# TensorE's first expert written out ahead of the expert loop, with the list, dispatch and bias products inside it

## The edit

Weights of the second expert (list entry 1 is always expert 1) are loaded without the list. The first gather's rows come from a product of three columns of `bring`, made as soon as the places are known, with the rest of expert 0's dispatch made later. The last normed rows go to DRAM before two of ACT's gate copies. PE's first piece is written out in `first_work`, which holds the products of the list, of dispatches 1 and 2 and of the biases; DVE adds these from PSUM (banks 3 and 4 in turn) without a copy by ACT, and `xe`'s second half for piece 0 is made in the middle of the list work. PE's loop starts at piece 1, with the branch for two groups first. POOL makes two subtractions of the gates around the first gather, and the load of `gfin` comes after the loads of expert 1.

```diff
-    return x % TT, x // TT, x % TT
+    return x % TT, x // TT, 3 + x % 2
...
-            for part in (3, 4):
-                pool.wait_ge(t.s_split, part - 2)
-                if part > 3:
-                    pool.wait_ge(t.s_left, 1)
-                pool.tensor_tensor(t.gexp[:, :, :], (t.gate if part == 3 else t.gexp)[:, :, :], t.bring[:, :, :, part], ALU.subtract).then_inc(t.s_left, 1)
...
-            for j in range(TT - 1):
+            for j in range(TT):
                 normed(j)
             act.wait_ge(t.s_gate, 1)
             act.activation(t.bring[:, :, :, 3], t.gate[:, :, :], ACT.Copy).then_inc(t.s_split, 1)
             act.wait_ge(t.s_route, 5)
-            act.activation(t.gT[:, :], bank[5][:, P:2 * P], ACT.Copy).then_inc(t.s_gT, 1)
-            normed(TT - 1)
...
-            pe.transpose(bank[5][:, P:2 * P], t.gate[:, :, :].rearrange("p a n -> p (a n)"), ident).then_inc(t.s_route, 1)
-            keep_running(pe, t, 3)
-            pe.wait_ge(t.s_gT, 1)
-            for x in range(TT):
-                gated_bias(pe, t, x)
-            keep_running(pe, t, 3)
+            pe.transpose(bank[3][:, 0:P], t.gate[:, :, :].rearrange("p a n -> p (a n)"), ident).then_inc(t.s_route, 1)
+            keep_running(pe, t, 2)
...
+            dve.wait_ge(t.s_tok, TT)
             step.link(dve.tensor_scalar(t.tie[:, :, :], t.sel[:, :, :], -UNROUTED, UNROUTED, ALU.mult, ALU.add))
             step.link(dve.tensor_tensor(t.place[:, :, :], halves(bank[6][:, 0:TT * E], E), t.tie[:, :, :], ALU.add))
+            moe["first found"](dve)
...
+            moe["first named"](dve)
...
+            dve.scalar_tensor_tensor(t.bring[:, :, :, 6], t.rank[:, :, :], 1.0, t.late[:, :, :], ALU.subtract, ALU.add).then_inc(t.s_ranked, 1)
...
+        for q in range(PAIRS):
+            sp.wait_ge(t.s_w1used, q + 1)
+            sp.dma_start(t.w1[:, 2 * q:2 * q + 2, :], t.d_w1[1, q]).then_inc(t.s_w1[q], 16)
+        for q in range(2):
+            sp.wait_ge(t.s_w2used, q + 1)
+            sp.dma_start(t.w2[:, 2 * q:2 * q + 2, :, :], t.d_w2[1, q]).then_inc(t.s_w2[q], 16)
         sp.wait_ge(t.s_lists, 1)
         n = piece_count(sp)
         last = sp.value_load(t.lists[0:1, P + 1:P + 2], min_val=E - 1, max_val=E + MORE - 1)
         sp.dma_start(t.gfin[:, :], t.d_gfin.partition_broadcast(P)).then_inc(t.s_fin, 16)
-        with sp.Fori(1, n) as i:
+        with sp.Fori(2, n) as i:
...
         pool.memset(t.xg[:, :], 0.0).then_inc(t.s_blank, 1)
+        gate_rest(3)
         pool.wait_ge(t.s_blank, 2)
         pool.wait_ge(t.s_u2out, 16 * TT)
         pool.wait_ge(t.s_gidx, 1)
         gather()
-        pool.wait_ge(t.s_lists, 1)
-        n = piece_count(pool)
+        gate_rest(4)
         pool.wait_ge(t.s_gidx, 2)
         pool.wait_ge(t.s_xt, 2)
         gather()
+        pool.wait_ge(t.s_lists, 1)
+        n = piece_count(pool)
...
-        for x in range(2 * TT):
-            act.wait_ge(t.s_bias, x + 1)
-            act.activation(t.kept[x], bank[bias_part(x)[2]][:, :], ACT.Copy).then_inc(t.s_kept, 1)
         turn(0)
-        act.wait_ge(t.s_acc, 2)
...
+        def list_rows():
+            pe.wait_ge(t.s_list, 1)
+            for c in range(LIST):
+                mm = pe.matmul(bank[7][0:1, c * P:(c + 1) * P], t.listcol[:, c:c + 1], ident, start=True, stop=True)
+            mm.then_inc(t.s_listrow, 1)
+            pe.wait_ge(t.s_diag, 1)
+            pe.matmul(bank[6][:, 0:P], t.kf[:, K_ONE:K_ONE + P], t.diag[:, :], start=True, stop=True).then_inc(t.s_first, 1)
+        def biases(*xs):
+            for x in xs:
+                if x > 1:
+                    pe.wait_ge(t.s_acc, x - 1)
+                gated_bias(pe, t, x)
+        def first_work():
+            last = NG - 1
+            pe.wait_ge(t.s_xe, 2)
+            pe.wait_ge(t.s_hfree, NG)
+            pe.wait_ge(t.s_ae, 1)
+            for k in range(K_EACH):
+                if k % 2 == 0:
+                    pe.wait_ge(t.s_w1[k // 2], 16)
+                for g in range(NG):
+                    mm = up(k, g)
+                    if k == 2 and g == 0:
+                        pe.wait_ge(t.s_slots, 2)
+                        dispatch(1)
+                    if k == 2 and g == last:
+                        biases(0, 1)
+                    if k == 3 and g == 1:
+                        biases(2, 3)
+                if k % 2:
+                    mm.then_inc(t.s_w1used, 1)
+                if k == 1:
+                    list_rows()
+            pe.wait_ge(t.s_efirst, 1)
+            pe.wait_ge(t.s_lists, 1)
+            spread_bias(0)
+            for g in range(NG):
+                if g == last:
+                    pe.wait_ge(t.s_slots, 4)
+                    turn_act(0, 0)
+                for k in range(K_EACH, KB):
+                    if g == 0 and k % 2 == 0:
+                        pe.wait_ge(t.s_w1[k // 2], 16)
+                    mm = up(k, g)
+                    if g == last and k % 2:
+                        mm.then_inc(t.s_w1used, 1)
+                    if g == 0 and k == K_EACH:
+                        biases(4, 5)
+                    if g == 0 and k == K_EACH + 2:
+                        biases(6, 7)
+                    if g == 1 and k == K_EACH + 2:
+                        pe.wait_ge(t.s_slots, 3)
+                        dispatch(2)
+                if g < last:
+                    mm.then_inc(t.s_up, 1)
+            pe.wait_ge(t.s_acc, 2 * TT)
+            turn(1)
+            for g in range(NG):
+                down(0, g, last)
...
+        pe.wait_ge(t.s_hot, 1)
+        for j in range(TT):
+            mm = pe.matmul(bank[5][0:CAP, 40:43], t.hot[:, j, :], t.bring[:, j, 0, 0:3], start=(j == 0), stop=(j == TT - 1), tile_position=(0, 0))
+        mm.then_inc(t.s_named, 1)
+        keep_running(pe, t, 6)
         pe.wait_ge(t.s_split, 3)
+        pe.wait_ge(t.s_gidx, 1)
+        pe.wait_ge(t.s_ranked, 1)
         dispatch(0)
-        for x in range(TT, 2 * TT):
-            pe.wait_ge(t.s_kept, x - TT + 1)
-            gated_bias(pe, t, x)
-        keep_running(pe, t, 8)
-        pe.wait_ge(t.s_list, 1)
-        for c in range(LIST):
-            mm = pe.matmul(bank[7][0:1, c * P:(c + 1) * P], t.listcol[:, c:c + 1], ident, start=True, stop=True)
-        mm.then_inc(t.s_listrow, 1)
-        pe.wait_ge(t.s_diag, 1)
-        pe.matmul(bank[6][:, 0:P], t.kf[:, K_ONE:K_ONE + P], t.diag[:, :], start=True, stop=True).then_inc(t.s_first, 1)
-        pe.wait_ge(t.s_slots, 2)
-        dispatch(1)
-        pe.wait_ge(t.s_kept, 2 * TT)
+        keep_running(pe, t, 3)
+        pe.wait_ge(t.s_gT, 1)
         turn(0)
+        first_work()
         pe.wait_ge(t.s_lists, 1)
         n = piece_count(pe)
-        pe.wait_ge(t.s_efirst, 1)
-        with pe.Fori(0, n) as i:
+        with pe.Fori(1, n) as i:
             pe.wait_ge(t.s_xe, i * 2 + 2)
             pe.wait_ge(t.s_hfree, i * NG + NG)
             pe.wait_ge(t.s_ae, i * NG + 1)
             tokens = pe.value_load(t.lists[0:1, bass.ds(i + 2 * P, 1)], min_val=0, max_val=SEQ)
-            with pe.If(tokens > (NG - 1) * G):
+            with pe.If(tokens < (NG - 1) * G + 1):
+                work(i, NG - 1)
...
+    def names(dve, chain, base):
+        row, spare = t.rowf[:, 7:8], t.rowf[:, 8:9]
+        chain.add(dve.tensor_tensor(row, t.rowf[:, 0:1], t.rowf[:, 1:2], ALU.add))
+        chain.link(dve.tensor_scalar(spare, t.rowf[:, 2:3], -SKIPPED, SKIPPED, ALU.mult, ALU.add), base)
+        dve.scalar_tensor_tensor(t.gidx[0:CAP, :], row, 0.25, spare, ALU.mult, ALU.add).then_inc(t.s_gidx, 1)
+    def first_found(dve):
+        t.pre = Chain(dve, t.s_pre)
+        dve.memset(t.gidx[CAP:P, :], int(SKIPPED)).then_inc(t.s_blank, 1)
+        find(dve, 0, t.pre, 0)
+    def first_named(dve):
+        dve.wait_ge(t.s_named, 1)
+        t.pre.link(dve.tensor_copy(t.rowf[:, 0:3], bank[5][0:CAP, 40:43]))
+        names(dve, t.pre, 0)
...
+        turn(0)
...
-        turn(0)
         slots(1, pre, 0)
-        for x in (6, 7, 0, 1, 2, 3, 4, 5):
+        for x in range(2 * TT):
             j, c, b = bias_part(x)
             half = t.h[:, j, c * SEQ:(c + 1) * SEQ]
-            dve.wait_ge(t.s_kept, x + 1)
-            dve.tensor_tensor(half, half, t.kept[x], ALU.add).then_inc(t.s_acc, 1)
+            dve.wait_ge(t.s_bias, x + 1)
+            dve.tensor_tensor(half, half, bank[b][:, :], ALU.add).then_inc(t.s_acc, 1)
```

More of the change, by code:

```diff
@@ L554, in _ @@
             act.wait_ge(t.s_route, 5)
-            act.activation(t.gT[:, :], bank[5][:, P:2 * P], ACT.Copy).then_inc(t.s_gT, 1)
-            normed(TT - 1)
+            act.activation(t.gT[:, :], bank[3][:, 0:P], ACT.Copy).then_inc(t.s_gT, 1)
             gate_rest(4)
@@ L1010, in _ @@
             step.link(dve.tensor_tensor(t.late[:, :, :], t.late[:, :, :], t.sel[:, :, :], ALU.mult))
-            step.link(dve.scalar_tensor_tensor(t.bring[:, :, :, 6], t.rank[:, :, :], 1.0, t.late[:, :, :], ALU.subtract, ALU.add))
```

(49 more changed lines are left out.)

## The computation

```python
logits = (t @ w_router + b_router).astype(F32)
top_val, top_idx = lax.top_k(logits, TOP_K)
gate = jax.nn.softmax(top_val, axis=-1)
...
def expert_block(args):
    xb, e = args
    h = xb @ w_mlp1[e] + b_mlp1[e]
    glu, lin = jnp.split(h, 2, axis=-1)
    glu = jnp.minimum(glu, SWIGLU_LIMIT)
    lin = jnp.clip(lin, -SWIGLU_LIMIT, SWIGLU_LIMIT)
    a = glu * jax.nn.sigmoid(SWIGLU_ALPHA * glu) * (lin + 1)
    return a @ w_mlp2[e] + b_mlp2[e]
ys = lax.map(expert_block, (xs, blk_e)).reshape(n_rows, D)
out = jnp.zeros((T, D), u.dtype).at[row_tok].add(ys * row_gate[:, None].astype(ys.dtype))
```

## The kernel as it stood

| what | value |
|---|---|
| median of 3 runs | 1520.4 us (1516.9 to 1521.43) |
| the profiled execution: time, span | 1517.54 us, 1515.7 us |
| mean granted clock of PE | 0.978 |
| busy shares of the span: PE, DVE, ACT, POOL | 91%, 47%, 39%, 20% |
| moved by DMA | 476.38 MB, mean 314 GB/s |
| chain that ended last | PE 56%, DMA 24%, DVE 9%, issue 6% |

### Its profile

One profiled execution on the slowest core, in us unless ns is written; L12 is line 12 of the kernel. 1 busy time (PEld: TensorE's weight loads), 2 busy tenths in 40 slices (PEclk: granted clock), 3 DMA queues, 4 the chain that ended last, 5 costly groups with the idle time before them and its releaser, 6 DMA issues.

```text
span 1515.7 us, 34165 instructions
## 1 busy us (share of the span) xinstructions
PE 1383.8 (91%) x12937; PEld 739.9 (49%) x12938; DVE 708.4 (47%) x1754; ACT 598.0 (39%) x1198; POOL 309.8 (20%) x205
## 2 busy tenths in 40 slices
PE   6999899899998989999999999999999999999882
PEld 4888677566876333444334333343343433434331
DVE  7999996886217423332233223332233322333237
ACT  4544347654325233333333333342333423334323
POOL 2778763412641000000000000000000000000000
PEclk9999999999999999999999999999999999999996
DMA  4222424112248699999999999999999999999996
GB/s 174 97 97 83 126 94 109 38 40 70 98 161 361 251 394 428 428 427 428 428 429 426 418 427 422 423 418 418 427 405 430 419 415 426 411 427 412 427 403 256
DMA packets 52947, 476.38 MB, mean 314 GB/s; under 512 B 10000, under 2 KB 10384, under 8 KB 28272
## 3 DMA queue, kind: packets, MB, share of 16 engines
q1 hardware_dynamic: 43280, 457.55, 73.8%
q0 software_dynamic: 8480, 16.79, 2.9%
q10 hardware_dynamic: 1152, 1.57, 0.4%
HBM read 471.55 MB, written 17.96 MB: 323 GB/s over the span
## 4 chain that ended last, share of the span: by engine, by line
PE 56%; DMA 24%; DVE 9%; issue 6%; ACT 2%; POOL 1%; DVEq 1%; SPq 0%; POOLq 0%; ACTq 0%
PE bank L1173 25%; DMA big<-in_d_w 23%; PE bank L1199 12%; PE bank L566 12%; DVE bank L831 2%; PE bank L1185 1%; DMA y_rows<-mix,sidx 1%; POOL ring_r L296 1%; PE bank L1166 1%; PE bank L670 1%; PE bank L1157 1%; PE bank L683 1%; DVE sm L883 1%; DVE negm L886 1%; PE bank L604 1%
## 5 line engine op out<-in xcount | busy, mean ns | idle before, releaser
L1173 PE MATMUL bank<-big,ring 128*32 128x512 f32 x4992 | 567.9, 600 | 47.2 <-DMA big<-in_d_w 28.4
L1173 PEld LDWEIGHTS bank<-big,ring 128*32 128x32 f32 x4992 | 151.8, 110 | 379.2 <-issue 331.8
L1199 PE MATMUL bank<-big,mix 128*32 128x256 f32 x4992 | 290.2, 382 | 13.7 <-DMA big<-in_d_w 13.7
L1199 PEld LDWEIGHTS bank<-big,mix 128*32 128x32 f32 x4992 | 163.8, 110 | 110.9 <-DMA big<-in_d_w 19.4
L1131 ACT ACTIVATE mix<-bank,sgate 32x256 f32<-32x256 f32 x384 | 178.7, 465 | 66.5 <-PE bank L1199 42.7
L1119 ACT ACTIVATE ring<-ring 128x256 f32<-128x256 f32 x96 | 40.0, 416 | 313.4 <-DVE ring L1332 313.4
L1066 POOL DMA_INDIRECT ring<-u_rows,gidx x34 | 34.4, 1013 | 559.0 <-PE bank L1166 545.4
L1116 ACT ACT_TABLE_LOAD x32 | 41.1, 1283 | 235.1 <-PE bank L1157 235.1
L566 PE MATMUL bank<-mix_r,sm_r 128*128 128x512 f32 x304 | 120.1, 395 | 8.8 <-POOL ring_r L296 8.8
L566 PE MATMUL bank<-mix_r,ring_r 128*128 128x512 f32 x320 | 125.3, 391 | 0.0
L566 PE MATMUL bank<-uT_r,sm_r 128*128 128x512 f32 x304 | 119.0, 391 | 0.0
(11 more groups left out here) (305 smaller groups left out, 1680.6 us busy)
## 6 DMA issues: line engine op xcount, KB each, us to landing
big<-in_d_w SPq DMA_DIRECT2D x192, 2048.0 KB, 21.0
ring<-in_d_dense SPq DMA_DIRECT2D x66, 512.0 KB, 3.2
big<-y_rows SPq DMA_DIRECT2D x2, 2048.0 KB, 21.1
xT<-in_d_xT SPq DMA_DIRECT2D x4, 512.0 KB, 5.7
uT<-in_d_x SPq DMA_DIRECT2D x1, 2048.0 KB, 10.3
u_rows<-xT SPq DMA_DIRECT2D x4, 512.0 KB, 4.2
xT<-y_rows SPq DMA_DIRECT2D x1, 2048.0 KB, 14.4
xT<-y_rows SPq DMA_DIRECT2D x4, 512.0 KB, 5.3
```

The source lines that it names most:

```text
L1173: mm = pe.matmul(halves(bank[g][c * G:(c + 1) * G, :], FC), t.xe[:, k, PLACE[g]:PLACE[g] + G], cols, start=(k == 0), stop=(k == KB - 1), t ...
L1199: mm = pe.matmul(bank[PY[g % 2]][c * G:(c + 1) * G, 0:FC], t.aT[:, g, x, b * G:(b + 1) * G], t.w2[:, b, x, c * FC:(c + 1) * FC], start=(b ...
```

## Measured

Run time went up by 0.67%.

The changed kernel takes 1527.28 us (median of 7 runs, 1525.59 to 1534.01) against 1519.64 us before (median of 7). The ratio is 1.0067, with a 95% interval of 1.0049 to 1.0084: slower by 0.5% to 0.8%.

The account below looks back on a forecast made before the run. Expert-weight DMA was taken to set the pace, so the moment of lasting saturation counts; -4.0 + 5.0 + 3 + 1.2 = +5 us, taken as +4 for some hiding, gave 1524 us, range 1517 to 1530.

Parts of the forecast that it names:

- What bounds the kernel: From 600 to 1480 us expert-weight DMA at 422 GB/s sets the pace; what counts is when DMA becomes saturated for good.
- the moment at which the first half of `w2` is asked for again: Second expert's weight loads: the `w2` halves were to come free about 4 us later than before.
- The earlier start: Start of PE's first piece: first gather issued near 483.6 us, PE starting near 491.6 us, 4.0 us sooner.
- the 6.3 us to its landing: First gather, ahead of piece 0: time from issue to landing about 6.3 us, the median of two gathers.
- What piece 0 takes in: PE's first piece: bias products 3.4 us, list's products 0.82 and 0.5 us, one more dispatch 0.3 us; together 5.0 us.
- The wait for the gated product of group 0: Piece 0: DVE serves piece 2's dispatch before group 0, so PE stands about 3 us before transposing group 0.
- The final norm's weights loaded inside the saturated stretch: Load of `gfin`, 0.5 MB, moves from idle DMA into the saturated stretch: 1.2 us at 422 GB/s.
- What may hide behind the jump into the loop: Where PE enters its loop after piece 0: part of the +5 us may hide there, so +4 was taken.

## Looking back

### Why the prediction was right, and which of its terms were mis-sized

The main cause of the measured slowdown is that piece 0 of the mixture, TensorE's first expert, got longer. From its first up product to its first down product TensorE (PE in the profile) takes 37.2 us in place of 23.7. So the last part of `w1` and both halves of `w2` are given back 12 us later, and DMA, which sets the pace of everything behind, moves 210 GB/s between 500 and 540 us in place of 310. The time went from 1519.6 to 1527.3 us (ratio 1.0067). With the bias products left out it was 1522.9 us, and with the dispatch of piece 2 also moved ahead of group 0's second half 1518.2 us, which is the time of before (ratio 0.9999).

**What bounds the kernel.** The prediction said that the expert weights' DMA sets the pace and that only the moment counts at which it becomes saturated. Right: between 500 and 540 us 4.0 MB are missing, 9.5 us at 422 GB/s (3.7 MB in a second trace of the changed kernel), and the changed kernel is 7.6 us slower by the medians and 10 us by the ratio. The time also follows the moment at which the first half of `w2` is asked for again, 529.3 us before:

| kernel | `w2` asked for again | later by | time above before, by the ratio |
|---|---|---|---|
| changed, no bias products, dispatch of piece 2 early | 529.6 us | 0.3 us | 0 |
| changed, no bias products | 534.7 us | 5.4 us | 5.6 us |
| changed, filler products ahead of piece 0 | 537.1 us | 7.8 us | 6.4 us |
| changed (second trace) | 541.0 us | 11.6 us | 10 us |

The forecast had put this moment 4 us later, and it came 12 us later; that is where it was too low.

**The earlier start, forecast as -4.0 us.** Too hopeful: it was -1.4 us in the first trace (494.25 against 495.61 us). Five traces share everything ahead of piece 0 (two of the changed kernel, and those with its branches put back, without the bias products, and with the early dispatch); in them the first product came between 491.15 and 494.25 us. It came at 494.22 us in the one other trace with the start of before, so the gain is not settled closer than 0 to 4.5 us. The gather was issued at 483.97 us, near the 483.6 forecast. But the 6.3 us to its landing were the median of two gathers, and the first of them alone had taken 7.2 us; in the changed kernel it took 7.9. In all eight traces the first gather's rows land 0.2 to 1.0 us behind a weight load of 2 MB that was issued 0.9 to 3.4 us ahead of it, which suggests, though no run tried it, that knowing the rows sooner moves their landing little. The transposes then ran at the lower clock, 1.51 us in place of 0.85.

**What piece 0 takes in, forecast as +5.0 us.** Near: four pairs of bias products at 1.06 us are 4.2 us (3.4 forecast), the list's products 1.2, the dispatch 0.3; together 5.7 us. Leaving the bias products and their additions out brought the time down by 4.4 us.

**The wait for the gated product of group 0, forecast as +3 us.** The mechanism was right: the dispatch of piece 2 sits late in group 1, and VectorE serves it first. TensorE stood 3.9 us. In the kernel without the bias products, moving that dispatch forward took away a wait of 4.2 us and 2.2 us of slower products behind it, and the time fell by 4.7 us.

**The clock, not in the forecast.** This is the missed term. TensorE stands ahead of piece 0 (6.3 us for the gates, 2.2 us for the gathered rows) and in the middle of it (3.9 us), and each time the granted clock is 0.50 in the stretch that follows, 1.2 in place of 2.4 GHz: 48 products take 7.27 us in place of 5.36, and 32 take 5.34 in place of 3.64, 3.6 us together, and 4.9 us in the second trace. With filler products keeping TensorE busy ahead of piece 0 the first of these went, and the time fell from 1527.6 to 1524.5 us. The Trainium skill's page "TensorE: Matmul & The Clock Gate", section "What's actually happening", says that the array's clock is throttled by default and that activity releases it; by that rule, the trace agrees: 0.50 after TensorE stood, 1.00 once products ran on.

**The final norm's weights loaded inside the saturated stretch, forecast as +1.2 us.** The load did move, from 494.0 to 544.8 us, but it was not tried alone, and stays an estimate.

**What may hide behind the jump into the loop, forecast as -1 us.** Wrong in its place: the wait ahead of piece 1 shrank from 4.51 to 0.63 us, but one of 6.45 us appeared ahead of piece 2. There DMA stays full (427 GB/s from 560 to 600 us). With piece 0 written out and the branches reordered in the old kernel, and nothing else, the wait moved in the same way and the time was 1514.9 us, 0.2% to 0.4% under before. That a gain of this size lies inside the change too, outweighed by the rest, is likely and was not measured apart.

The sum for piece 0 by the first trace, -1.4 + 5.7 + 3.9 + 3.6 = +11.8 us, is close to the 12.2 us by which the first down product comes later; the forecast had -4.0 + 5.0 + 3 = +4. The predicted 1524 us was 3 us under the measured median, and the range of 1517 to 1530 us held it. But the forecast rise of 4 us was only about half of the measured 7.6 us (10 by the ratio), its range held faster and slower alike, and its largest chance, 0.45, stood on a change within 0.3%, where slower by more than that came. So the chain of causes was right, and that the number came so near owes something to the width of the range.

### What to carry to other kernels

Before filling an engine's waits with other work, ask whether that engine is itself what releases the bottleneck: here TensorE's first piece frees the weight buffers, and giving them back 5.4, 7.8 and 11.6 us later went with 5.6, 6.4 and 10 us more of time. Ask of every product moved into such a stretch which engine serves its result, and what that engine then does later: the dispatch cost TensorE 0.3 us and a wait of 3.9 us. Count standing twice, as the wait and as the slower products behind it, and look where a handover's wait falls before judging it: with 6.66 us ahead of piece 2 DMA stayed at 427 GB/s, while 4.51 us just after piece 0 went with DMA at 384 GB/s. And take a transfer's time from the one transfer that is meant: the first gather took 7.2 us, the median of two was 6.3.

### What the runs showed of the hardware

TensorE's first passes through the loop have waits of 4.5 to 8.1 us that the profile ends with "issue" only; later handovers are 0.2 to 0.6 us. Written out and reordered, the same kernel has them ahead of other pieces. The DMA view of 600 to 640 us (queue, packets, MB, share of the 16 engines) shows the queue "q8 instruction" with more packets where such a wait occurs, here in the changed kernel's trace with the wait of 6.84 us, and then in its second trace without it:

```profile
q8 instruction: 5, 0.08, 0.9%
```

```profile
q8 instruction: 3, 0.05, 0.5%
```

The Trainium skill's page "Runtime: NRT & Kernel Launch", section "Instruction fetch mechanics", says that a taken branch whose target is outside the window held by the engine forces a DMA fetch before execution goes on. By that rule, the traces agree in where the waits lie and in the extra packets, but no run here isolates the fetch, nor shows why the wait ahead of piece 3 is in one trace of the changed kernel and not in the other.
